# Feed-forward block products of a decoder step continue in the first product's PSUM bank

### Which function is being tuned?

```python
D_MODEL = 1024; D_FF = 4 * D_MODEL
def decoder_layer(x, c, ...):
    ...
    h = rms_norm(x, ln2_pre_l) * (1 + sc2) + sh2
    f = jnp.square(jax.nn.relu(h @ w_ff1_l)) @ w_ff2_l
    x = x + g2 * rms_norm(f, ln2_post_l)
    return x, new_state
```

### What was edited?

The seven products are taken in another order and in three banks per pair instead of four. `P1`, `P6`, `P67` and `P4` run in one bank `a`, each continuing on the sum that is there; `P5` and `P53` run in bank `c`, `C11` alone in `b`. Between two products of a bank ScalarE copies the partial sum out (`P1`, `P6`, `P5`), or VectorE reads it in an addition (`P67`). VectorE adds for `C11`, `P67` and `P53`. The right chunk's first half comes from the bank after `P4`, with ReLU. The places of the splits, weight sums and hidden splits in ScalarE's and VectorE's programs change with it, and `P4` becomes the last product and the last unit of a pair.

```diff
@@ -177,6 +177,10 @@
 SQUARE, ROOT = plan_norms()
 MOD_AT = (7, 11, 15, 19)
 LATE_BANK = (1, 2, 5, 6, 0)
+
+
+PRODUCTS = ("P1", "C11", "P6", "P5", "P67", "P53", "P4")
+ADDED = ("P6", "P67", "P53", "P4")
 
 
 def plan_banks():
...
@@ -251,9 +255,9 @@
                 for u in range(4):
                     take(("w1", 2 * i + u // 2, u % 2), (4 * i + u) % 3)
                 continue
-            a, b, c, d = (0, 1, 3, 2) if p % 2 == 0 else (4, 5, 7, 6)
-            take(("P1", p), a), take(("P6", p), b), take(("C11", p), a), take(("P67", p), b)
-            take(("P5", p), c), take(("P4", p), d), take(("P53", p), c)
+            a, b, c = (4, 5, 6) if p % 2 == 0 else (0, 1, 2)
+            for product, bank in zip(PRODUCTS, (a, b, a, c, a, c, a)):
+                take((product, p), bank)
         for nh in range(2):
             for t in range(NT + 1):
                 take(("w2", f, nh, t), LATE_BANK[t] if nh and f == QF - 1 else 3 + t)
...
@@ -263,7 +267,6 @@
 USE = plan_banks()
 
 
-PRODUCTS = ("P1", "P6", "C11", "P67", "P5", "P4", "P53")
 MIXED = {"P5": 1, "P6": 2, "P67": 3, "P4": 4}
 
 
...
@@ -524,7 +527,7 @@
         def last_unit(n):
 
             kind, i = PIECES[n]
-            return ("P53", i) if kind == "w1" else ("w2", i, 3)
+            return ("P4", i) if kind == "w1" else ("w2", i, 3)
 
         def quarter_tokens(parts, k, x):
 
...
@@ -1467,7 +1470,7 @@
                     pe.wait_ge(S["mix_lo"], MIXED[product])
                 pe.wait_ge(S["unit_lo"], UNIT_NO[product, p])
                 out = claim((product, p))
-                more = product in ("C11", "P67", "P53")
+                more = product in ADDED
                 for k in range(4):
                     mm(out[:, 0:HN], hi[:, k, :], x_hi[:, k, :], k == 0 and not more, False)
                     mm(out[:, 0:HN], hi[:, k, :], x_lo[:, k, :], False, False)
...
@@ -1970,42 +1973,69 @@
                 hi_until(AT[("w1", p)] + 3)
             run(tok_hi[:, 0:4, 1, :], h_raw[:, 4:8, 0, :]).then_inc(S["mix_hi"], 1)
 
-            def hidden_hi(n, count):
+            def squared_hidden(n):
 
                 st = stage_tok[:, n % 2, :, :]
-                link(run(st, st, ACT.Relu))
                 run(st, st, ACT.Square).then_inc(S["w1_squared"], 1)
-                act.wait_ge(S["w1_squared"], count)
+
+            def hidden_hi(n):
+
+                act.wait_ge(S["w1_squared"], n + 1)
+                st = stage_tok[:, n % 2, :, :]
                 run(hid_hi[:, n % 8, :].rearrange("p (x t) -> p x t", x=2), st[:, :, 0:HP]).then_inc(S["w1_hi"], 1)
                 run(hid_s[:, n % 8, 0:TS].rearrange("p (x t) -> p x t", x=2), st[:, :, HP:HN]).then_inc(S["w1s_hi"], 1)
 
-            def pair_outputs(p):
-
-                if p % 4:
-                    hi_units(1)
-                if p > 4:
-                    evacuated(act, ("P67", p - 1))
-                free(run(p1_kept[:, :], full(act, ("P1", p))[:, 0:HN]), ("P1", p))
-                if p % 4:
-                    evacuated(act, ("P53", p - 1))
-                    hidden_hi(2 * p - 2, 2 * p)
-                else:
-                    hi_units(3)
-                hi_units(2)
+            def left_chunk(p):
+
+                evacuated(act, ("P53", p))
+                link(run(stage_tok[:, 0, :, :], stage_tok[:, 0, :, :], ACT.Relu))
+                squared_hidden(2 * p)
+
+            def right_chunk(p):
+
                 act.wait_ge(S["w1_done"], 2 * p)
                 act.wait_ge(S["w1s_done"], 2 * p)
-                free(run(stage_tok[:, 0, 0, :], full(act, ("C11", p))[:, 0:HN]), ("C11", p))
-                evacuated(act, ("C11", p))
-                hi_units(4)
+                ins = run(stage_tok[:, 1, 0, :], full(act, ("P4", p))[:, 0:HN], ACT.Relu)
+                free(ins, ("P4", p))
                 evacuated(act, ("P4", p))
-                hidden_hi(2 * p + 1, 2 * p + 1)
+                squared_hidden(2 * p + 1)
+
+            def keep(out, product, p, read):
+
+                if p > 4:
+                    evacuated(act, (read, p - 1))
+                free(run(out[:, :], full(act, (product, p))[:, 0:HN]), (product, p))
+
+            def pair_outputs(p):
+
+                if p % 4:
+                    left_chunk(p - 1)
+                    right_chunk(p - 1)
+                    hidden_hi(2 * p - 2)
+                else:
+                    hi_units(1)
+                keep(p1_kept, "P1", p, "C11")
+                if p % 4:
+                    hidden_hi(2 * p - 1)
+                else:
+                    hi_units(2)
+                hi_units(3)
+                keep(u2_kept, "P6", p, "P53")
+                hi_units(1)
+                keep(p5_kept, "P5", p, "P67")
+                hi_units(2)
+                evacuated(act, ("P67", p))
+                link(run(stage_tok[:, 1, 1, :], stage_tok[:, 1, 1, :], ACT.Relu))
+                hi_units(1)
 
             for f in range(QF):
                 if f:
                     for p in range(4 * f, 4 * f + 4):
                         pair_outputs(p)
-                    evacuated(act, ("P53", 4 * f + 3))
-                    hidden_hi(8 * f + 6, 8 * f + 8)
+                    left_chunk(4 * f + 3)
+                    right_chunk(4 * f + 3)
+                    hidden_hi(8 * f + 6)
+                    hidden_hi(8 * f + 7)
                     hi_units(5)
                 else:
                     act.wait_ge(S["mix_lo"], 4)
...
@@ -2465,17 +2494,15 @@
             lo_until(AT[("wo", 3)] + 3)
 
 
-            def hidden_lo(n, count):
+            def hidden_lo(n):
 
                 st = stage_tok[:, n % 2, :, :]
-                dve.wait_ge(S["w1_squared"], count)
-                dve.wait_ge(S["w1_hi"], count)
+                dve.wait_ge(S["w1_hi"], n + 1)
                 hi = hid_hi[:, n % 8, :].rearrange("p (x t) -> p x t", x=2)
                 minus(hid_lo[:, n % 8, :].rearrange("p (x t) -> p x t", x=2), st[:, :, 0:HP], hi).then_inc(S["w1_done"], 1)
-                dve.wait_ge(S["w1s_hi"], count)
+                dve.wait_ge(S["w1s_hi"], n + 1)
                 hi = hid_s[:, n % 8, 0:TS].rearrange("p (x t) -> p x t", x=2)
-                minus(hid_s[:, n % 8, TS:2 * TS].rearrange("p (x t) -> p x t", x=2), st[:, :, HP:HN], hi)\
-                    .then_inc(S["w1s_done"], 1)
+                minus(hid_s[:, n % 8, TS:2 * TS].rearrange("p (x t) -> p x t", x=2), st[:, :, HP:HN], hi)                    .then_inc(S["w1s_done"], 1)
 
             for p in range(4):
                 for n in (2 * p, 2 * p + 1):
...
@@ -2515,48 +2542,46 @@
 
             def add(out, product, p, kept):
 
-                ins = nc.vector.tensor_tensor(out, full(dve, (product, p))[:, 0:HN], kept, ALU.add)
-                free(ins, (product, p))
-                evacuated(dve, (product, p))
+                free(nc.vector.tensor_tensor(out, full(dve, (product, p))[:, 0:HN], kept[:, :], ALU.add), (product, p))
 
             def pair_outputs(p):
 
                 sums = p % 4 < 3
+                if p % 4 == 0:
+                    lo_units(3)
+                lo_units(1)
+                if sums:
+                    weight_sums(p + 1, (1, 2))
                 if p % 4:
-                    if sums:
-                        weight_sums(p + 1, (1, 2))
-                    lo_units(1)
-                    hidden_lo(2 * p - 1, 2 * p - 1)
+                    hidden_lo(2 * p - 2)
+                lo_units(1)
+                if p % 4:
+                    hidden_lo(2 * p - 1)
+                dve.wait_ge(S["w1_done"], 2 * p - 1)
+                dve.wait_ge(S["w1s_done"], 2 * p - 1)
                 evacuated(dve, ("P1", p))
-                add(u2_kept[:, :], "P6", p, p1_kept[:, :])
-                if p % 4:
-                    hidden_lo(2 * p - 2, 2 * p)
-                else:
-                    lo_units(2)
-                    weight_sums(p + 1, (1, 2))
-                    lo_units(1)
+                add(stage_tok[:, 0, 0, :], "C11", p, p1_kept)
+                lo_units(1)
                 if sums:
                     weight_sums(p + 1, (3,))
-                lo_units(2)
-                add(u3_kept[:, :], "P67", p, p1_kept[:, :])
+                lo_units(1)
                 if sums:
                     weight_sums(p + 1, (4,))
                 lo_units(1)
-                dve.wait_ge(S["w1_hi"], 2 * p)
-                dve.wait_ge(S["w1s_hi"], 2 * p)
-                add(stage_tok[:, 1, 1, :], "P5", p, u3_kept[:, :])
+                dve.wait_ge(S["w1_done"], 2 * p)
+                dve.wait_ge(S["w1s_done"], 2 * p)
+                evacuated(dve, ("P5", p))
+                add(stage_tok[:, 1, 1, :], "P67", p, p5_kept)
                 lo_units(1)
-                add(stage_tok[:, 1, 0, :], "P4", p, u3_kept[:, :])
-                lo_units(2)
-                evacuated(dve, ("C11", p))
-                add(stage_tok[:, 0, 1, :], "P53", p, u2_kept[:, :])
+                add(stage_tok[:, 0, 1, :], "P53", p, u2_kept)
```

(44 more changed lines are left out.)

### What did one profiled run look like?

How to read it: one execution, slowest core, us unless ns; L and a number is a source line. 1 busy time by engine, 2 the same in 40 slices (tenths; PEclk the granted TensorE clock), 3 DMA queues, 4 the chain that set the end, 5 groups by cost and what they waited for, 6 DMA issues and landing times.

```text
span 823.9 us, 12909 instructions
## 1 busy us (share of the span) xinstructions
PE 776.7 (94%) x4704; PEld 623.2 (76%) x4704; DVE 508.3 (62%) x1013; ACT 378.8 (46%) x762; POOL 113.7 (14%) x160
## 2 busy tenths in 40 slices
PE   6899999999978989899989999999999999999997
PEld 2576577788735566578679988899888998899885
DVE  0534678999758964434736743497247955398455
ACT  4545532233456754424664433477125752168331
POOL 2034213269423320010000000000000000000000
PEclk9999999999989999999999999999999999999999
DMA  8924421213359879783313321132212241132603
GB/s 310 364 73 133 163 81 49 67 52 123 103 183 334 262 241 342 289 268 103 115 52 103 103 91 63 52 103 103 102 52 73 83 153 56 47 103 103 217 0 116
DMA packets 68290, 111.87 MB, mean 136 GB/s; under 512 B 5426, under 2 KB 30590, under 8 KB 68090
## 3 DMA queue, kind: packets, MB, share of 16 engines
q1 hardware_dynamic: 62114, 96.08, 34.6%
q0 software_dynamic: 4224, 10.37, 3.9%
q10 hardware_dynamic: 1888, 4.59, 1.5%
HBM read 103.62 MB, written 9.09 MB: 137 GB/s over the span
## 4 chain that ended last, share of the span: by engine, by line
PE 79%; DVE 6%; DMA 5%; issue 4%; ACT 3%; POOLq 2%; POOL 1%; DVEq 0%; SPq 0%; ACTq 0%
PE bank L889 75%; PE bank L892 4%; DMA raw<-in_ada_w 2%; DVE w_split L2045 1%; POOLq L754 1%; DMA raw<-in_w_in 1%; ACT w_split L1536 1%; POOL pages L756 1%; DMA bias_rows<-probs 1%; DVE w_split L602 1%; DMA cst<-in_consts 0%; DVE keys L2045 0%; ACT h_raw L1561 0%; DVE tok_lo L2045 0%; DVE probs L2313 0%
## 5 line engine op out<-in xcount | busy, mean ns | idle before, releaser
L889 PE MATMUL bank<-w_split,hid_hi 128*128 128x512 f32 x512 | 158.9, 392 | 0.0
L889 PE MATMUL bank<-tok_hi,w_split 128*128 128x288 f32 x640 | 135.4, 298 | 8.8 <-DVE stage L2518 5.0
L889 PEld LDWEIGHTS bank<-tok_hi,w_split 128*128 128x128 f32 x640 | 105.6, 189 | 11.1 <-DVE w_split L2045 5.6
L889 PEld LDWEIGHTS bank<-w_split,hid_hi 128*128 128x128 f32 x512 | 95.9, 188 | 20.7
L889 PE MATMUL bank<-w_split,hid_lo 128*128 128x512 f32 x256 | 100.1, 391 | 0.0
L889 PE MATMUL bank<-act_hi,w_split 128*128 128x512 f32 (+1 forms) x272 | 96.1, 411 | 1.9 <-DVE act_lo L2045 1.8
L889 PE MATMUL bank<-tok_lo,w_split 128*128 128x288 f32 x320 | 94.8, 296 | 0.0
L2045 DVE TENSOR_TENSOR w_split<-raw,w_split 128x512 fp32r<-128x512 f32 x84 | 55.7, 686 | 50.2 <-ACT w_split L1561 49.5
L1561 ACT ACTIVATE w_split<-raw 128x512 fp32r<-128x512 f32 x84 | 50.2, 622 | 70.0 <-PE bank L889 69.9
L889 PEld LDWEIGHTS bank<-act_hi,w_split 128*128 128x128 f32 (+1 forms) x272 | 50.8, 187 | 20.7 <-issue 6.3
L602 DVE TENSOR_TENSOR w_split<-raw,w_split 128x2048 fp32r<-128x2048 f32 (+2 forms) x21 | 46.0, 2192 | 32.6 <-ACT w_split L1536 32.4
(11 more groups left out here) (279 smaller groups left out, 1426.1 us busy)
## 6 DMA issues: line engine op xcount, KB each, us to landing
raw<-in_w_ff SPq DMA_DIRECT2D x32, 1024.0 KB, 5.3
raw<-in_ada_w SPq DMA_DIRECT2D x18, 1024.0 KB, 6.0
raw<-in_w_in SPq DMA_DIRECT2D x10, 1024.0 KB, 5.4
pages<-in_ada_w SPq DMA_DIRECT2D x6, 1024.0 KB, 8.5
pages<-in_cache_k SPq DMA_DIRECT2D x24, 256.0 KB, 5.3
v_pages<-in_cache_v SPq DMA_DIRECT2D x24, 256.0 KB, 5.5
raw<-in_w_out SPq DMA_DIRECT2D x4, 1024.0 KB, 8.7
x_in<-in_x_prompt SPq DMA_DIRECT2D x1, 2048.0 KB, 10.2
```

What stands on the lines that cost most here:

```text
L889: return nc.tensor.matmul(out, lhsT, rhs, start=start, stop=stop, skip_group_check=True)
```

### How fast was the old version?

| what | us |
|---|---|
| median of 3 runs | 829.29 (827.12 to 831.5) |
| profiled execution, its own time | 825.55 |
| its span in the trace | 823.9 |
| PE busy (matmuls) | 776.7 (94%) |
| DVE busy (VectorE) | 508.3 (62%) |
| ACT busy (ScalarE) | 378.8 (46%) |
| granted TensorE clock, mean | 0.99 of full |

### Faster or slower?

Change in run time: +1.4%.

| kernel | median us | runs | ratio to before (95% interval) |
|---|---|---|---|
| before | 829.8 | 827.12 to 831.5 | 1 |
| changed | 840.4 | 834.62 to 843.01 | 1.0135 (1.0088 to 1.0182) |

What follows compares the result with a forecast made beforehand. TensorE was taken to pace the changed pairs, with ScalarE's new order starting VectorE late and stalling P4. Stalls of 17.4 and 1.4 us less a gain of 1.8 us gave +17 us: 846 us, range 834 to 853.

Steps and rivals of the forecast that it cites:

- TensorE sets the pace where the change acts, and the matmul count stays: Twelve later column pairs of the first feed-forward product: matmuls of 0.131 us pace the time, a pair of seven products 11.0 us.
- VectorE gets the next pair's high part 4.3 us after the end of the last product: From a group's second pair on, VectorE idles until ScalarE finishes the pair before and makes the high part, at T+4.3.
- 7.9 us of VectorE's work until the last product may go on: Five low parts, four weight sums, two hidden splits and two additions before P4 may continue in its bank, at T+12.3.
- A stall of 2.9 us in six pairs: Second and third pair of three groups: TensorE could start P4 at T+9.4 but waits until T+12.3; 17.4 us in all.
- 0.5 us in the last pair of a group: Last pair of each group: no weight sums to make, so a stall of only about 0.5 us, 1.4 us in all.
- A gain of 0.6 us in the first pair: First pair of each group: an estimated stall of 1.1 us replaces one of 1.7, a gain of 1.8 us in all.
- The estimate of the stall that is left (1.1 us): First pair of each group: the TensorE stall estimated to remain after the change, in place of 1.7 us.
- The way to the other side, 824.3 us with VectorE never dry: Early ScalarE high parts let lighter VectorE remove 5.0 us of waits on additions; faster by over 0.5% had chance 0.06.
- The strongest rival: In the experiments: four products in one bank, each behind a read, and one more ScalarE copy cost by themselves; no chance given.

### Why was the prediction right?

The change was predicted to make the kernel slower by 17 us, through ScalarE's order; it made it slower by 10.6 us (829.8 to 840.4 us), through that order. The main cause is this: early in the second and third pair of each group of four, VectorE stands idle for 3.76 us, because the high part of a weight unit (its half of the split weights, made on ScalarE) that it needs first comes on ScalarE behind the ReLU, squares and splits of the pair before. VectorE then works without a pause to the addition that lets the last product go on in its bank, and TensorE waits for it: 13.46 us per pair instead of 11.13. With this one high part moved forward on ScalarE, and nothing else changed, the kernel took 828.29 us, against 840.4 us with the change alone and 829.8 us before.

- **TensorE sets the pace where the change acts, and the matmul count stays.** Right: 4704 matmuls before and after. The three groups of four pairs grew from 139.27 to 151.02 us, by 11.75 us, nearly all of it waits and the slower product behind each (1.68 instead of 1.60 us); the second product took 51.3 us per group in both.
- **VectorE gets the next pair's high part 4.3 us after the end of the last product.** It was 3.81 us. Only 0.5 us of ScalarE's work on the pair's left chunk was still to do then, not 0.9, and what follows ScalarE's copy of `P1` starts 0.29 us after it, not 0.35. This is the term that was most off in the long pairs. Meanwhile two weight sums whose data were there stood in VectorE's queue through the idle 3.76 us, and with them put ahead of the wait the kernel took 833.12 us. The trace agrees there with the Trainium skill, which says that the queues of ScalarE and VectorE are strictly first in, first out ("PSUM — Partial Sum Buffer", section "Engine vs sequencer instructions").
- **Then 7.9 us of VectorE's work until the last product may go on.** Right within 0.1 us: from 542.88 to the matmul at 550.87 are 8.0 us, signal included. The terms that the prediction lists add up to 7.8 us; the missing 0.1 us is the second weight sum, which starts 0.72 us behind the first, not 0.60. With 1.33 us of this work moved into the idle time each long pair became 1.33 us shorter.
- **A stall of 2.9 us in six pairs.** It was 2.34 us, for the 0.5 us above; 14 us rather than 17.4 us in six pairs. The prediction put all of it on the last product, `P4`; the trace shows a wait of 0.52 us two products earlier, before `P67`, for ScalarE's copy of the sum after `P6`. That copy stands on ScalarE behind the high part of a weight sum, for which ScalarE waited 1.65 us on the late VectorE.
- **0.5 us in the last pair of a group.** It was none, 11.13 us as before: ScalarE was earlier by just as much. That takes 1.4 us from the sum.
- **A gain of 0.6 us in the first pair.** It was 0.9, 0.8 and 0.6 us in the three groups (13.04 us before; 12.14, 12.20 and 12.47 us after), by one wait of 0.66 to 1.0 us for a copy where 1.68 us for an addition had been. The estimate of the stall that is left (1.1 us) had no working behind it. With 14 us for the long pairs and none for the last, the 11.75 us are complete.
- **The way to the other side, 824.3 us with VectorE never dry.** It did not come, since VectorE ran dry. With the high part early, the three waits of 1.68 us did go, but 0.67 to 1.00 us per group came in their place and 0.2 us in each later pair, so only about 0.6 us of the 5.0 us was left in the trace (groups of 138.7 against 139.3 us), and the time cannot be told from that of before (0.9939 to 1.0009).

The strongest rival was that the continuation in one bank costs by itself, since the waits in the profile are all put down to readers of that bank. With the two waiting products in banks of their own, their continued sums left out, the kernel took 840.13 us; VectorE's round was still 13.48 us, a group took 49.9 instead of 50.2 us, and TensorE waited 1.77 us before another product, in the third and fourth pair instead of the second and third. A wait that goes away while the round and the time stay was a symptom. And with the old banks and additions but one high part made later, the kernel before took 856.57 us; of the 8.2 us that this added to a group, about 1.5 us came from TensorE's clock, granted at its lower level (1.2 GHz) behind one of the waits. What the bank chain costs beside the order was not separated; it is at most what the kernel with the early high part has left, 0.67 to 1.00 us in a first pair and 0.2 us in each later one.

Where the expected gain went: VectorE was relieved of 24 additions and 13.6 us of busy time, in a stage in which it was 86% to 88% busy before. What that could give back were waits of 5.0 us, and the same change left VectorE idle for 3.76 us in three pairs of each group; two of them, which also have weight sums to make, cost TensorE 2.34 us each.

### What carries over to other kernels?

When work is taken from an engine that is nearly full, look at what its first instruction of each round now waits for: an engine that starts late and works without a break sets the round, however much was taken from it. Follow a wait to the loop behind it before blaming the buffer that it names: here, banks of their own for the waiting products only moved the wait. Where the inputs of the next round are made on an engine that also finishes the last round, put the one that others wait for first.

### What did the runs show of the hardware?

A wait of VectorE on the signal of its own instruction just before comes with 0.12 us, which the prediction had not looked for. In the changed kernel the second of the weight sums waits for the signal of the first and starts 0.72 us after it (544.21 after 543.49); between two instructions of the same size without such a wait there are 0.60 us (549.67 after 549.07). The additions show the same. In the kernel before each addition was followed by one (`evacuated(dve, ...)` in `add`), and the next instruction began 0.49 us after the addition (its row says 0.45 us for the addition itself, the next start is 544.82 after 544.33). In the changed kernel, which drops this wait, it began after 0.37 us (550.64 after 550.27), the row of the addition still saying 0.45 us. That is 0.12 us per addition, beside the two additions that went. Neither wait was taken out or put in by itself, so that the wait is the cause is read from the order of the program and not shown by a run.
